# The low-rank gate in four column groups, and five value jobs that read the low rows in their old home

**Profile.** One profiled execution on the slowest core, in us unless ns is written; L12 is line 12 of the kernel. 1 busy time (PEld: TensorE's weight loads), 2 busy tenths in 40 slices (PEclk: granted clock), 3 DMA queues, 4 the chain that ended last, 5 costly groups with the idle time before them and its releaser, 6 DMA issues.

```text
span 890.1 us, 12851 instructions
## 1 busy us (share of the span) xinstructions
PE 809.1 (91%) x5380; PEld 626.5 (70%) x5380; DVE 394.5 (44%) x716; ACT 272.0 (31%) x520; POOL 73.5 (8%) x96
## 2 busy tenths in 40 slices
PE   2899999998999999999999989988999888697885
PEld 1889999887887788999999978877533333232331
DVE  5646652986456549232323275657122211111228
ACT  6558012555144465222222250120212212111122
POOL 2200300000001100000000010002011110100000
PEclk9999999999899999999999999998999989988998
DMA  9331647213234331322232263169999999999974
GB/s 308 115 121 63 201 130 261 54 48 108 54 100 137 109 124 50 95 72 95 71 96 71 90 252 120 29 258 414 361 420 420 419 420 421 420 420 418 414 309 150
DMA packets 68362, 183.36 MB, mean 206 GB/s; under 512 B 7491, under 2 KB 42531, under 8 KB 57264
## 3 DMA queue, kind: packets, MB, share of 16 engines
q1 hardware_dynamic: 56848, 149.18, 44.8%
q0 software_dynamic: 10768, 30.93, 9.7%
q10 hardware_dynamic: 688, 2.43, 0.8%
HBM read 170.36 MB, written 25.56 MB: 220 GB/s over the span
## 4 chain that ended last, share of the span: by engine, by line
PE 68%; SPq 10%; DVE 9%; DMA 7%; ACT 4%; issue 2%; POOL 0%; DVEq 0%; POOLq 0%; ACTq 0%
PE bank L1788 16%; PE bank L1789 15%; PE bank L1790 15%; SPq L624 7%; PE bank L2193 7%; DMA wgu<-in_w_exp_up 3%; SPq L628 3%; PE bank L2217 3%; DMA ring<-in_w_out 1%; PE bank L2013 1%; PE bank L2024 1%; DMA ring<-in_w_q 1%; DMA Xg<-h_rows,idx 1%; PE bank L2031 1%; PE bank L2040 1%
## 5 line engine op out<-in xcount | busy, mean ns | idle before, releaser
L1788 PE MATMUL bank<-hT,ring 128*128 128x288 f32 (+4 forms) x608 | 182.8, 301 | 9.6 <-POOL osb L712 7.0
L1790 PE MATMUL bank<-hT,ring 128*128 128x288 f32 (+4 forms) x608 | 181.0, 298 | 0.0
L2193 PE MATMUL bank<-wgu,XT 128*64 128x512 f32 x512 | 123.8, 639 | 27.0 <-DMA wgu<-in_w_exp_up 23.5
L1788 PEld LDWEIGHTS bank<-hT,ring 128*128 128x128 f32 (+1 forms) x608 | 114.3, 188 | 14.0 <-issue 10.4
L2193 PEld LDWEIGHTS bank<-wgu,XT 128*64 128x64 f32 x512 | 42.7, 147 | 104.5 <-issue 101.3
L1790 PEld LDWEIGHTS bank<-hT,ring 128*128 128x128 f32 (+1 forms) x608 | 114.5, 188 | 0.6
L1220 DVE TENSOR_TENSOR ring<-ring,ring 128x2048 fp32r<-128x2048 f32 (+2 forms) x32 | 66.9, 2091 | 98.3 <-ACT ring L878 98.2
L878 ACT ACTIVATE ring<-ring 128x2048 fp32r<-128x2048 f32 (+2 forms) x32 | 55.1, 1724 | 108.6 <-PE bank L1790 108.6
L1709 DVE TENSOR_TENSOR act<-bank,sil 128x256 f32<-128x256 f32 x16 | 6.8, 425 | 145.4 <-PE bank L2203 122.3
L1789 PE MATMUL bank<-hlo_r,ring 128*128 128x288 f32 x240 | 70.7, 295 | 0.0
L1789 PE MATMUL bank<-osb,ring 128*128 128x296 f32 (+4 forms) x224 | 67.9, 303 | 0.0
(11 more groups left out here) (365 smaller groups left out, 1468.8 us busy)
## 6 DMA issues: line engine op xcount, KB each, us to landing
wd<-in_w_exp_down SPq DMA_DIRECT2D x32, 1024.0 KB, 26.3
wgu<-in_w_exp_gate SPq DMA_DIRECT2D x26, 1024.0 KB, 26.4
wgu<-in_w_exp_up SPq DMA_DIRECT2D x26, 1024.0 KB, 28.2
ring<-in_w_in SPq DMA_DIRECT2D x17, 1024.0 KB, 5.2
wgu<-in_w_exp_gate SPq DMA_DIRECT2D x12, 512.0 KB, 17.0
wgu<-in_w_exp_up SPq DMA_DIRECT2D x12, 512.0 KB, 18.0
expert_rows<-in_zero SPq DMA_DIRECT2D x9, 512.0 KB, 10.3
ring<-in_w_in SPq DMA_DIRECT2D x8, 512.0 KB, 5.3
```

The lines of the kernel that those rows point to most:

```text
L1788: pe.matmul(out, sh, mh, start=first, stop=False)
L1790: return pe.matmul(out, sl, mh, start=False, stop=last)
L2193: ins = pe.matmul(bk[t, :].rearrange("p (h f) -> p h f", h=2), XT[:, kc, t], wgu[n][a][:, :, kc, :], start=(kc == 0), stop=(kc == KC - 1))
```

**Starting point.**

| | before |
|---|---|
| median of 3 runs | 896.82 us (893.03 to 897.83) |
| profiled execution, its time / its span | 891.93 us / 890.1 us |
| PE busy, share of the span | 809.1 us (91%) |
| DVE / ACT / POOL busy | 394.5 / 272.0 / 73.5 us |
| PE busy from 34 to 50 us, from 50 to 120 us | 15.45 of 16 us, 70.00 of 70 us |
| PE busy from 120 to 215 us, from 215 to 250 us | 93.50 of 95 us, 32.09 of 35 us |
| mean granted clock of PE from 215 to 250 us | 0.90 |
| PE waiting for the move of the low rows (L1034) | 2.8 us, once |
| DMA busy from 620 to 890 us (mean of 16 engines) | 0.95 |

**Task.**

```python
def mixer_inputs(u, w_in_l, w_alpha2_l, b_alpha_l):
    z = u @ w_in_l
    q, k, v, gq, gk, gv, ga, gr, gate_pre = jnp.split(z, split_points(), axis=-1)
    ...
    gv = gv.reshape(lead + (GLA_HEADS, GLA_HV))
    log_a = jax.nn.log_sigmoid((ga @ w_alpha2_l + b_alpha_l).astype(jnp.float32)) / GLA_TAU
    ...

def reference(...):
    hp = layer_norm(jnp.concatenate([meta, x_prompt], axis=1), ln_emb_g, ln_emb_b)
    ...                                   # w_in is (1024, 5904): 1024 rows, so 8 blocks of 128 in each product
    y_attn = swa_prompt(q, k, v, attn_sink[l])
    og, s_p = gla_scan(front_pad(gq, pad_g), front_pad(gk, pad_g), front_pad(gv, pad_g),
                       front_pad(log_a, pad_g), s0, GLA_CHUNK)
    y_gla = gla_output(og[:, pad_g:], gr, gla_norm_g[l])
    mix = merge_branches(y_attn, y_gla, gate_pre, b_gate[l], w_attn_br[l], w_gla_br[l], w_out[l])
    hp = layer_norm(DN_ALPHA * hp + mix, ln1_g[l], ln1_b[l])
    ff = hier_moe(hp, ...)                # 32 experts of width 256, top 2
    hp = layer_norm(DN_ALPHA * hp + ff, ln2_g[l], ln2_b[l])
```

**Modification.** The `ga` weights are stored 32 columns wide, the upper 16 zero, and are no longer split: the two jobs multiply them, as plain fp32, by hT_hi and by hT_lo, 16 products a job, in turn into four groups of 32 columns of the array. Each group leaves a partial sum on its own 32 partitions of the bank. `w2` is laid out four times, at partitions 0, 32, 64 and 96 with zeros between, so that the decay product over 128 rows adds the four partial sums. GpSimd writes the zeros and issues four loads of w2 in place of one. The five value jobs of group 0 read hT_lo in its old home and no longer wait for the copy; the switch to the new home comes after them.

```diff
@@ -36,6 +36,7 @@
 CH = 64
 NCH = SEQ // CH
 RANK = 16
+RANK_COLS = 32
 N_EXP, N_GRP, EPG, F = 32, 4, 8, 256
 EPS = 1e-5
 ALPHA = 2.0 ** 0.25
@@ -330,7 +331,7 @@
         w_high = ctx.enter_context(nc.sbuf_tensor("w_high", [P, 10], f32r))
         tbi = ctx.enter_context(nc.sbuf_tensor("tbi", [P, 2, COLS], i32))
         tbw = ctx.enter_context(nc.sbuf_tensor("tbw", [P, COLS], f32))
-        w2 = ctx.enter_context(nc.sbuf_tensor("w2", [RANK, GH * HK], f32))
+        w2 = ctx.enter_context(nc.sbuf_tensor("w2", [P, GH * HK], f32))
         y0, y1, junk2 = sb("y0", [P, TILES, D]), sb("y1", [P, TILES, D]), sb("junk2", [P, D])
         late_hot = sb("late_hot", [P, TQ])
         half_sum, late_tok = small[:, 226:236].rearrange("p (i c) -> p i c", c=2), small[:, 236:237]
@@ -368,6 +369,7 @@
         y_d = nc.dram_tensor("expert_rows", [2 * TQ, D], f32, kind="Internal").ap()
 
         w2_in = sem("w2_in")
+        pads_zero = sem("pads_zero")
         h_scaled = sem("h_scaled")
         xn_ready = sem("xn_ready")
         y_sum = sem("y_sum")
@@ -484,8 +486,8 @@
                 src = A["w_q"].rearrange("(k p) n -> p k n", p=P)[:, :, x:x + 256]
                 return place, [(place, src)] if x else [(place[:, :, P:], src[:, :, P:])]
             if n == "ga":
-                place = slot[:, 0:KC * RANK].rearrange("p (k n) -> p k n", n=RANK)
-                return place, [(place, w_in[:, :, C_GA:C_GA + RANK])]
+                place = slot[:, 0:KC * RANK_COLS].rearrange("p (k n) -> p k n", n=RANK_COLS)
+                return place, [(place[:, :, 0:RANK], w_in[:, :, C_GA:C_GA + RANK])]
             cols = {"kv": C_K, "gq": C_GQ, "gk": C_GK, "gv": C_GV, "gatesA": C_GATE, "gatesB": C_GATE + D}
             name = n if n == "kv" else n[:-1]
             if name == "gr":
@@ -504,15 +506,13 @@
 
         def flat(n):
 
-            w = KC * RANK if n == "ga" else 4 * 256 if n[:3] == "brA" else SLOT
+            w = 4 * 256 if n[:3] == "brA" else SLOT
             c, high = PLACE[CHUNKS.index(n) % RING], PLACE[RING + (1 if n == "q0" else CHUNKS.index(n) % 2)]
-            if n == "ga":
-                return ring[:, c, 0:w], ring_r[:, c, 0:w], ring_r[:, c, w:2 * w]
             return ring[:, c, 0:w], ring_r[:, c, 0:w], ring_r[:, high, 0:w]
 
         def parts(n):
 
-            w = RANK if n == "ga" else 256
+            w = 256
             _, low, high = flat(n)
             return [ap.rearrange("p (k n) -> p k n", n=w) for ap in (high, low)]
 
@@ -701,8 +701,12 @@
 
         @block.gpsimd
         def _(pool):
+            pool.memset(chunk("ga")[:, :, RANK:], 0.0)
+            pool.memset(w2[:, :], 0.0).then_inc(pads_zero, 1)
             wait_inputs(pool)
-            pool.dma_start(w2[:, :], A["w_alpha2"][0]).then_inc(w2_in, 16)
+            pool.wait_ge(pads_zero, 1)
+            for j in range(4):
+                pool.dma_start(w2[32 * j:32 * j + RANK, :], A["w_alpha2"][0]).then_inc(w2_in, 16)
             pool.dma_start(lng, A["ln_emb_g"].partition_broadcast(P)).then_inc(ln_in, 16)
             pool.dma_start(lnb, A["ln_emb_b"].partition_broadcast(P)).then_inc(ln_in, 16)
 
@@ -917,7 +921,8 @@
             drain_q(0, 0)
             turned(2)
             turned_rest(2)
-            high("ga")
+            wait_chunk(act, "ga")
+            act.sem_inc(w_hi, 1)
             high("q1")
             drain_q(1, 0)
             for i in (3, 4):
@@ -1251,13 +1256,14 @@
             normalise(0, h, 4, ROWS_ALL[4]).then_inc(xn_ready, 1)
             turned(2)
             turned_rest(2)
-            low("ga")
+            dve.wait_ge(w_hi, CHUNKS.index("ga") + 1)
+            dve.sem_inc(w_split, 1)
             low("q1")
             for i in (3, 4):
                 turned(i)
                 turned_rest(i)
             for x in range(2):
-                drain(("ga", x), gaT[0:RANK, x * HA:x * HA + HA], bank(("ga", x))[0:RANK, 0:HA])
+                drain(("ga", x), gaT[:, x * HA:x * HA + HA], bank(("ga", x))[:, 0:HA])
             dve.wait_ge(tables_in, 16)
 
             def decay(g):
@@ -1825,7 +1831,7 @@
             def decay_job(g):
                 for x in range(2):
                     bk = open_bank(("la", g, x))
-                    full(pe.matmul(bk[:, 0:HA], w2[0:RANK, g * P:g * P + P], gaT[0:RANK, x * HA:x * HA + HA], start=True,
+                    full(pe.matmul(bk[:, 0:HA], w2[:, g * P:g * P + P], gaT[:, x * HA:x * HA + HA], start=True,
                                    stop=True))
 
             def wait_turned(n):
@@ -1846,10 +1852,18 @@
             query_job(2, 0)
             query_job(3, 0)
             wait_turned(5)
+            pe.wait_ge(pads_zero, 1)
             for x in range(2):
-                feature_job(("ga", x), parts("ga"), slice(0, RANK), x * HA, HA)
+                bk = open_bank(("ga", x))
+                t = slice(x * HA, x * HA + HA)
+                for kc in range(KC):
+                    for n, part in enumerate((hT_hi, hT_lo)):
+                        j = (2 * kc + n) % 4
+                        ins = pe.matmul(bk[32 * j:32 * j + RANK_COLS, 0:HA], chunk("ga")[:, kc, :], part[:, kc, t].bitcast(f32),
+                                        start=(kc < 2), stop=(kc >= KC - 2))
+                full(ins)
             wait_job(pe, ("ga", 1))
-            pe.wait_ge(w2_in, 16)
+            pe.wait_ge(w2_in, 16 * 4)
             decay_job(0)
             decay_job(1)
             for t in range(4):
@@ -1979,7 +1993,9 @@
                 if 0 <= u - 3 < n:
                     values(u - 3)
 
-            phase["lo"] = lambda k: lo_r[:, k, :] if k < 5 else lo_ln[:, k - 5, :]
+            def moved_low(k):
+
+                return lo_r[:, k, :] if k < 5 else lo_ln[:, k - 5, :]
 
             def output_gate(t, x):
 
@@ -2017,8 +2033,9 @@
                         if g:
                             output_gate(t, x)
                         else:
-                            pe.wait_ge(lo_moved, 1)
                             gla_values(t, (x,))
+                if g == 0:
+                    phase["lo"] = moved_low
                 for i in range(4):
                     bk = open_bank(("go", g, i))
                     pe.matmul(bk[:, 0:HV], am[:, b, i * P:i * P + P], gv[:, i, gcol], start=True, stop=False)
```

**Predicted.** The prediction took TensorE to bound the kernel where the change acts, busy nearly without a gap from 34 to 215 us. Its terms, 1 + 0.5 + 2.9 + 1.8 = 6.2 us, gave 890.6 us, range 885 to 896.

**Outcome.** Faster: a run takes 1.2% less time than it did.

The changed kernel takes 883.20 us (median of 4 runs, 881.50 to 884.19) where the kernel before takes 896.68 us (893.03 to 897.83); the ratio is 0.9882 with a 95% interval of 0.9856 to 0.9907, so about 10.6 us less (8.3 to 12.9). The profiled executions differ by 9.7 us (spans 890.1 and 880.4 us).

The account below looks back on a forecast made before the run.

Parts of the forecast that it names:

- The wait: At group 0's value jobs: TensorE idles about 2.9 us until ScalarE has moved the low rows; reading the old home removes that.
- The fear that VectorE, busy on until 224 us, would take over the wait: At the low rows: VectorE would hold TensorE up instead; one of three conditions for 899.1 us.
- the forecast's way to a slower kernel: Gate and value jobs: overlap only in pairs, clock falling as before in both places, VectorE taking over the wait; 899.1 us.
- groups that overlap only in pairs: In the gate: only neighbouring products overlap, 64 x 0.14 = 9 us, a loss of 2.3 us.
- a clock that falls as before: After the gate and behind the low rows' wait: TensorE's clock falls as before; one condition for 899.1 us.
- The clock behind the wait: Value job after the wait: 0.21 us a product against 0.12 later, about 2.2 us over 24 products; 1.8 us taken.
- The gate's products: In the gate: 32 plain fp32 products, 64 passes over four column groups, replace about 6.7 us; gain of 1 us taken.
- four groups that overlap in full: In the gate: 64 x 0.07 = 4.5 us, a gain of 2 us.
- The clock after the gate: After the thin gate products: half clock for some 3.4 us loses 1.6 us; fuller array use may avoid 0.5 us.
- the two of the gate: At the gate: 1 us from its products and 0.5 us from the clock after them.

**Why the forecast was right in its direction and too small.**

**The main cause.** The kernel is 10.6 us faster (ratio 0.9882) because TensorE no longer idles for the low rows, runs at full clock behind both places of the change, and has a shorter gate, and because nothing later took the time back. By the traces the larger share is the wait for the low rows and what it did to the clock: with the five value jobs alone changed the kernel took 0.9940 of its time before, 5.4 us less, and the stretch from the turn of group 0's keys to its first output products fell from 25.06 to 19.47 us. The rest is the gate: with it alone changed the kernel took 0.9949 of its time, 4.6 us less. The intervals of the two ratios overlap, so the times alone do not rank the shares.

**The wait was sized rightly.** The forecast took 2.9 us for TensorE's idle time until ScalarE had moved the low rows. The trace of before shows 2.8 us, and after the change the first value job follows the state products without a gap. The fear that VectorE, busy on until 224 us, would take over the wait did not come true: no wait of TensorE is left between 200 and 240 us. The other two conditions of the forecast's way to a slower kernel, groups that overlap only in pairs and a clock that falls as before, did not come either.

**The clock behind the wait was right in kind and too small.** The forecast gave it 1.8 us, 2.2 us for 24 slower products with a discount for doubt. The first value job and the state products behind it took 6.48 us before (220.90 to 227.38) and 3.66 us after (214.57 to 218.23): 2.8 us. The forecast's 2.2 us left out the job's first product (0.58 in place of 0.31 us) and the state products (1.00 in place of 0.63 us). Filling the gap with 24 extra products, while the wait itself stayed, kept the granted clock at 1.00 where it had been 0.50 and gave 2.8 us back by itself. It was the idle time, and not the freshly copied data or the state products ahead, that slowed the job; the clock fell there in all five traces that kept the gap, the one of before among them, and in none of the three without it. The price varies: from the turn of the keys to the output products those five took 23.75 to 25.06 us, against 22.30 us with the gap filled, so the fall cost 1.5 to 2.8 us, and the profiled kernel before is the dearest of them.

**The gate's products were mis-sized: this term missed by the most.** The change issues the gate's products as 64 passes in turn to four column groups. The forecast set four groups that overlap in full (a gain of 2 us) against pairs only (a loss of 2.3 us) and took a gain of 1. The 64 passes took 4.17 us, 0.065 us each, beside 0.25 to 0.28 us for a pass alone: four groups overlap in full, although each product's two passes go to the same group one behind the other. The gain was 2.5 us, 1.5 us more than forecast. The page "TensorEngine Tiling (Array Packing)" of the Trainium skill, Overview, gives up to 4x where the small dimension is 32 or less; the trace agrees: the eight lone passes of the decay products, 128 columns wide, took 1.99 to 2.26 us, 3.8 to 4.3 times as long a pass.

**The clock after the gate was mis-sized too, and the runs point to other products than the forecast named.** The forecast gave 0.5 us of a possible 1.6 us to fuller use of the array in the gate. In the profiled pair the whole came: 1.73 us (18.06 us between the two groups of decay products before; 16.33 us with the gate alone changed, and the same pace of 0.15 us at once after the full change). But wider gate columns were not needed for it: with the pause ahead of the queries filled and the gate left thin, the clock fell behind decay products over 16 rows and stayed up behind decay products over 128 rows (w2 padded with zeros), both 2.26 us long. So the layout of w2, made for adding the partial sums, probably kept the clock up; with two traces in which it fell behind 16 rows, against four with 128 rows in which it did not, that is indicated and not shown. It stays open, too, what any one execution does: with the value jobs alone changed and with the gap filled, both with thin decay products, the half clock came earlier, behind a pause of 2.4 us ahead of the gate, where those decay products had not yet run. The changed kernel has such a pause too (2.2 us) and showed no fall behind it in its trace, which the change does not explain.

**The sum.** By the traces: 2.5 for the gate's products, 1.7 for the clock after it, 2.8 for the wait, 2.8 for the clock behind it, 9.8 us in all, less some 0.65 us by which the changed kernel's queries began later in the profiled execution (34.59 against 33.94 us). That is the 9.1 us found at group 0's first output products. One small gain lies inside the late start and was in no term of the forecast: without the split of the gate's weights ScalarE's work just ahead of the queries took 1.81 us in place of 2.01 us. The forecast summed 6.2 us: every term had the right sign, and the two of the gate were discounted by half or more. The forecast 890.6 us is 7.4 us above the median of 883.2 us, which lies under the stated range's lower end of 885 us; the ratio applied to the 896.8 us from which the forecast started gives 886.2 us, inside the range.

**What to carry to other kernels.**

A wait of TensorE costs its length and, when the clock falls, something in the work behind it as well, here up to as much again: 2.8 us for the wait, and 1.5 to 2.8 us behind it in the five traces that have it. Read the distance between matmuls behind each gap, not only the gap, and put the work that needs nothing new (here jobs whose data were still in their old home) into the wait.

Products with few output columns can go to four groups of 32 columns of the array as plain fp32, although such a product alone takes two passes of 0.25 to 0.28 us where an fp32r product took 0.14 us: here 64 passes in 4.17 us beat 48 single-pass products in 6.67 us and need no split of the weights.

**What the runs showed of the hardware that was not expected.**

Two fp32 passes in a row to the same column group do not hold up the other groups: 0.065 us a pass over four groups, 0.116 us over two, 0.25 to 0.28 us alone (296, 256 and 296 columns streamed; the lone passes fill 128 columns of the array, the others 32).

Decay products of the same length (2.26 us for eight passes) and the same output, over 16 rows or over 128 of which most are zero, left the clock differently: granted 0.50 behind the first, 1.00 behind the second, in one execution each of two kernels that differ in little else (the second also writes the zeros on GpSimd, and reached the place 1.1 us later).

Stretches at 1.2 GHz moved between kernels that did not differ there: about 3.4 us behind the gate in the kernel before, the same length ahead of it where only the value jobs, far behind, were changed. A single profile shows that such a stretch can happen, not that it will.
